# Attention on TensorE: the first group's transposes of the last step move between the second and third pass of this step's second-half scores

## The chip, the cores and the metric

The kernel runs on one core of one Trainium2 chip. Its five engines each follow a stream of instructions of their own and meet at semaphores: TensorE (PE) multiplies and transposes into PSUM, VectorE (DVE) and ScalarE (ACT) read PSUM and write SBUF, GpSimd (POOL) has little to do here, SyncE (SP) starts the transfers. The metric is the device time of one execution in microseconds: 2355.91 us before, the median of three runs from 2353.43 to 2357.88 us.

## The reference, cut to what matters

One inference step of two layers over 1024 sample tokens and 128 prompt tokens, width 1024. Layer 0 mixes tokens by a Fourier transform, layer 1 is differential attention; both are gated and added to the input, and a last norm closes. The change lies in the attention of the 1024 sample tokens, 8 heads, each with two sets of queries and keys of width 128 (the two halves) and values of width 256, over 1024 own and 128 cached keys:

```python
s = jnp.einsum('bqhcd,bkhcd->cbhqk', qi, k).astype(jnp.float32) * scale
p = jax.nn.softmax(s, axis=-1)
a = (p[0] - lam * p[1]).astype(v.dtype)
return jnp.einsum('bhqk,bkhv->bqhv', a, v)
...
o = rms_norm(o, subln) * (1.0 - lam_init)
return gated_out(o.reshape(b, n, D_INNER), g, w_out)
```

## The kernel before, in words

The stages run one after another: modulation, the gate projection and Fourier mixing of layer 0, an output projection, the projections of layer 1, attention (`attention`, from L1817), the second output projection and the last norm. Only the order of PE in attention changes.

A step of attention is one head and one tile of 128 queries: 8 heads times 8 tiles are 64 steps. Products are taken in three passes over numbers split into a high and a low part (high times high, high times low, low times high). `scores` (L1934) computes one half of a step: three passes of three matmuls (L1951), 128 queries against 384 keys each, into PSUM banks 0 to 2 for the first half and 3 to 5 for the second. It can call a function between its second and third pass (`turn_between`). The semaphore `score` rises after the third pass.

DVE takes the maximum of a half over its three banks (`maximum`, L2088); ACT takes the exponential with its sum, into SBUF (`exponential`, L2027). When both halves are there DVE forms the factor of the second (`weigh`, L2108 and L2110) and adds that half to the first (`combine`, L2120).

The combined 128 x 1152 weights are transposed on PE in three groups of 4, 4 and 1 tiles (`turn`, L1965), all into the one PSUM bank TURN. After each group ACT writes the high part (`high_half`, L2036) and DVE the low part (`low_half`, L2098); only then may the next group go into the bank. `turn(.., 0)` also waits for `combined`. `apply` (L1984) multiplies a group with the values: 12, 12 and 3 matmuls. Then come the norm of the head's output (`mean_square`, L2046 to L2052, and `normalise`, L2059, on ACT, `scale_factor`, L2129, on DVE), two transposes of it on PE (`turn_o`, L1995) and the gate on DVE (`gate`, L2141, for whose first use the gate tensor `g` must have come in from memory). `apply(.., 0)` of the next step waits for `gated`.

The steps are interleaved by hand. One turn of the loop is called a rotation (`rotate`, on each engine, unrolled by `rotations`, L1876); in it, `now` is this step, `ahead` the next, `back` the last and `back2` the one before. Each engine has a written order and works strictly through it:

- PE: second-half scores of `now`, `turn` 0 of `back`, first-half scores of `ahead` (with `turn_o` of `back2` between its second and third pass), `turn` 1, `apply` 0, `turn` 2, `apply` 1, `apply` 2 of `back`.
- DVE: `scale_factor` of `back2`, `maximum` of the second half of `now`, `low_half` 0 of `back`, `gate` of `back2`, `weigh` of `now`, `low_half` 1 of `back`, `maximum` of the first half of `ahead`, `low_half` 2 of `back`, `combine` of `now`.
- ACT: `mean_square` and `normalise` of `back2`, `high_half` 0 of `back`, `exponential` of the second half of `now`, `high_half` 1 and 2 of `back`, `exponential` of the first half of `ahead`.

Rotation 0 has no `back`; in the last rotations there is no `now`. So 63 rotations hold both a second-half score and a `turn` 0. SP loads queries, keys, values and gates of the heads from its own queue; no wait of it is touched.

Of the kernel before, what the change touches and what calls it, by code (L numbers as in the profile page):

```python
# [47 lines left out]
def passes(w_hi, w_lo, x_hi, x_lo):  # L48

    return ((w_hi, x_hi), (w_hi, x_lo), (w_lo, x_hi))  # L50
# [1766 lines left out]
def attention(nc, sh, keys_in, v_d, past_v, g_d, y_d, ahead):  # L1817
# [8 lines left out]
    with ExitStack() as ctx:  # L1826
# [49 lines left out]
        def rotations(eng, rotate):  # L1876

            for pair in range(H // 2):  # L1880
                last = pair == H // 2 - 1
                for m in range(0 if pair == 0 else 2, STEPS + 2):
                    rotate(pair, m, last)

        def step(i, m, last):

            if m < 0 or (last and m >= STEPS):
                return None
            return i + m // STEPS, m % STEPS
# [3 lines left out]
        @block.sync  # L1893
        def _(sp):
            def load_values(n, s):

                for part, v in enumerate((v_hi, v_lo)):
                    values = v[:, s].bitcast(F32)
                    sp.dma_start(values[:, 0:QT, :], v_d[part][n][:, 0:QT]).then_inc(v_in[s], 16)
                    sp.dma_start(values[:, QT, :], past_v[part][n]).then_inc(v_in[s], 16)  # L1900

            def load_g(n, s):
                sp.dma_start(g[:, s], g_d[n][:, :, 0:NS]).then_inc(g_in[s], 16)

            def store(n, s):
                sp.wait_ge(gated, QT * n + QT + 1)
                sp.dma_start(y_d[n][:, :, 0:NS], g[:, s]).then_inc(y_out[s], 16)

            load_values(0, 0)
            for half in range(2):  # L1910
                keys_in.load(sp, 1, 1, half)
            load_g(0, 0)
            load_values(1, 1)
            load_g(1, 1)
            for semaphore, count in sh.values_stored:
                sp.wait_ge(semaphore, count)
            with sp.Fori(0, H // 2 - 1) as i:
                for s in range(2):
                    sp.wait_ge(av_done, QT * (2 * i + s + 1))
                    for half in range(2):  # L1920
                        keys_in.load(sp, 2 * i + 2 + s, s, half)
                    load_values(2 * i + 2 + s, s)
                    store(2 * i + s, s)
                    sp.wait_ge(y_out[s], 16 * i + 16)
                    load_g(2 * i + 2 + s, s)
            ahead(sp)
            for s in range(2):
                store(H - 2 + s, s)
            sh.heads_stored = [(y_out[s], 16 * H // 2) for s in range(2)]

        @block.tensor
        def _(pe):

            def scores(at_step, half, turn_between=None):  # L1934
                if at_step is None:
                    if turn_between is not None:
                        turn_between()
                    return
                i, m = at_step
                s, t = m // QT, m % QT  # L1940
                if t == 0:

                    pe.wait_ge(qk_in[s][half], 96 * i + 96)

                pe.wait_ge(expd, 2 * (STEPS * i + m) + half + 1)
                tok = slice(t * P, (t + 1) * P)
                for j, (a, x) in enumerate(passes(*(x[:, half, tok] for x in q[s]), *(x[:, half, :] for x in k[s]))):
                    if j == 2 and turn_between is not None:
                        turn_between()
                    for c in range(NCH):  # L1950
                        mm = pe.matmul(ps[:, 3 * half + c, 0:CH], a, x[:, c * CH:(c + 1) * CH],  # L1951
                                       start=(j == 0), stop=(j == 2))
                mm.then_inc(score, 1)

            def rotate(pair, m_, last):
                def turn(at_step, n):
                    if at_step is None:
                        return
                    i, m = at_step
                    if n == 0:  # L1960
                        pe.wait_ge(combined, STEPS * i + m + 1)

                    pe.wait_ge(at_lo_done, NG * (STEPS * i + m) + n + 1)
                    for j, kt in enumerate(GROUPS[n]):
                        mm = pe.transpose(ps[:, TURN, j * P:(j + 1) * P], e[:, m % 2, 0, kt * P:(kt + 1) * P], sh.ident[:, :])  # L1965
                    mm.then_inc(turned, 1)

                def apply(at_step, n):

                    if at_step is None:  # L1970
                        return
                    i, m = at_step
                    s = m // QT
                    if n == 0:
                        if m % QT == 0:
                            pe.wait_ge(v_in[s], 64 * i + 64)

                        pe.wait_ge(gated, STEPS * i + m + 1)

                    pe.wait_ge(at_lo_done, NG * (STEPS * i + m) + n + 2)  # L1980
                    for kt in GROUPS[n]:
                        for j, (a, x) in enumerate(passes(at_hi[:, kt, :], at_lo[:, kt, :],
                                                          v_hi[:, s, kt, :], v_lo[:, s, kt, :])):
                            mm = pe.matmul(ps[:, OB, 0:UC], a, x, start=(kt == 0 and j == 0),  # L1984
                                           stop=(kt == TT - 1 and j == 2))
                    if n == NG - 1:
                        mm.then_inc(av_done, 1)

                def turn_o(at_step):
                    if at_step is None:  # L1990
                        return
                    i, m = at_step
                    pe.wait_ge(on_done, STEPS * i + m + 1)
                    for h in range(2):
                        mm = pe.transpose(ps[:, OB, UC + h * P:UC + (h + 1) * P], on[:, m % 2, h * P:(h + 1) * P], sh.ident[:, :])  # L1995
                    mm.then_inc(o_turned, 1)

                now, ahead = step(pair, m_, last), step(pair, m_ + 1, last)
                back, back2 = step(pair, m_ - 1, False), step(pair, m_ - 2, False)
                if last and m_ > STEPS:  # L2000
                    back = None
                scores(now, 1)
                turn(back, 0)
                scores(ahead, 0, lambda: turn_o(back2))
                turn(back, 1)
                apply(back, 0)
                turn(back, 2)
                apply(back, 1)
                apply(back, 2)

            scores((0, 0), 0)
            rotations(pe, rotate)

        @block.scalar
# [385 lines left out]
```

## Time and profile before

| | |
|---|---|
| median of three runs | 2355.91 us |
| the profiled execution | 2359.92 us, its span 2357.6 us |
| mean granted clock of TensorE | 0.964 of full speed |
| PE, PE weight loads | 2204.4 us (94%), 2117.1 us (90%) |
| DVE, ACT | 1153.1 us (49%), 789.0 us (33%) |
| attention's scores, first and last start | 1602.0 and 2100.1 us into the span |

The busy time of PE counts a matmul from its start to a modelled end, and matmuls overlap, so short gaps between two of them don't show as idle. The weight loads (PEld) are separate rows; one stands before each matmul. The times in rows are us from the start of the span; in brackets stands how long the engine sat idle before the row and what ended that. Two DVE rows in direct succession overlap by up to 0.08 us.

### The profile page before, as it was taken

To read this page: it belongs to the slowest core of one execution; us is meant where nothing else is said; L and a number is where in the kernel's file an instruction comes from. 1 tells how busy PE (TensorE), PEld (TensorE's weight loads), DVE (VectorE), ACT (ScalarE), POOL (GpSimd) and SP (SyncE) were. 2 spreads that over 40 slices of the span, in tenths; PEclk is the share of its full clock that TensorE was granted. 3 is DMA by queue.
4 is the path that set the end of the run, shared out by engine and by line. 5 is a ranking of instruction groups with operands and counts; after the bars stand their busy time and mean duration, and the time that the engine had idled before them with its cause. 6 is when DMAs were issued, how large, how long until landed. Compare 5 with 4: busy or idle time off the path is not lost. (4 is left out here: it accounts for less than half of the span.)

```text
span 2357.6 us, 33328 instructions
## 1 busy us (share of the span) xinstructions
PE 2204.4 (94%) x13738; PEld 2117.1 (90%) x13738; DVE 1153.1 (49%) x1556; ACT 789.0 (33%) x1335; POOL 123.8 (5%) x52
## 2 busy tenths in 40 slices
PE   6799879987997899999999999998999999989995
PEld 2799857987997899999999999998999999979995
DVE  1874296275122744444431122225888888865113
ACT  2411043214111312112132133335676666663111
POOL 0300000000000212122100000000000000000000
PEclk9899989798998899999999999999999999999997
DMA  6573155177232354565642444435443333305224
GB/s 268 217 248 122 73 184 173 45 262 275 84 102 101 125 143 119 154 191 130 154 145 84 173 165 168 148 120 218 152 152 135 146 127 129 159 20 196 103 76 181
DMA packets 104255, 351.59 MB, mean 149 GB/s; under 512 B 12752, under 2 KB 36432, under 8 KB 93904
## 3 DMA queue, kind: packets, MB, share of 16 engines
q1 hardware_dynamic: 102992, 345.32, 42.5%
q10 hardware_dynamic: 1152, 4.72, 0.5%
q8 instruction: 79, 1.29, 0.2%
q14 instruction: 32, 0.26, 0.0%
HBM read 235.13 MB, written 114.82 MB: 148 GB/s over the span
## 5 line engine op out<-in xcount | busy, mean ns | idle before, releaser
L540 PE MATMUL p_ps<-p_h_hi,p_w_hi 128*128 128x384 f32 x1152 | 263.9, 336 | 16.3 <-DVE p_h_lo L685 16.3
L540 PE MATMUL p_ps<-p_h_lo,p_w_hi 128*128 128x384 f32 x1152 | 263.2, 336 | 0.0
L540 PE MATMUL p_ps<-p_h_hi,p_w_lo 128*128 128x384 f32 x1152 | 262.8, 335 | 0.0
L540 PEld LDWEIGHTS p_ps<-p_h_hi,p_w_hi 128*128 128x128 f32 x1152 | 206.8, 189 | 17.3 <-issue 13.4
L540 PEld LDWEIGHTS p_ps<-p_h_lo,p_w_hi 128*128 128x128 f32 x1152 | 207.0, 189 | 0.0
L540 PEld LDWEIGHTS p_ps<-p_h_hi,p_w_lo 128*128 128x128 f32 x1152 | 206.6, 189 | 0.0
L1691 PE MATMUL o_ps<-o_y_hi,o_w_hi 128*128 128x384 f32 x768 | 176.8, 338 | 28.0 <-DVE o_w_lo L1736 25.2
L1984 PE MATMUL a_ps<-a_v_hi,a_at_hi 128*128 128x256 f32 x576 | 174.2, 302 | 3.7 <-DVE a_g L2141 3.7
L2027 ACT ACTIVATE a_e<-a_ps,a_nmax 128x1152 f32<-128x1152 f32 x127 | 155.3, 1223 | 62.2 <-DVE a_nmax L2088 62.2
L1691 PE MATMUL o_ps<-o_y_lo,o_w_hi 128*128 128x384 f32 x768 | 175.8, 336 | 0.0
L1691 PE MATMUL o_ps<-o_y_hi,o_w_lo 128*128 128x384 f32 x768 | 175.3, 336 | 0.0
L2088 DVE TENSOR_REDUCE a_nmax<-a_ps 128x1 f32<-128x1152 f32 x127 | 171.8, 1353 | 0.5 <-PE a_ps L1951 0.5
L526 PE MATMUL p_ps<-p_w_hi,p_h_hi 128*128 128x256 f32 x576 | 164.6, 286 | 0.0
L1691 PEld LDWEIGHTS o_ps<-o_y_hi,o_w_hi 128*128 128x128 f32 x768 | 138.0, 190 | 29.6 <-DVE o_w_lo L1736 25.5
L1984 PE MATMUL a_ps<-a_v_lo,a_at_hi 128*128 128x256 f32 x576 | 163.5, 284 | 0.0
L1984 PE MATMUL a_ps<-a_v_hi,a_at_lo 128*128 128x256 f32 x576 | 163.2, 283 | 0.0
L526 PE MATMUL p_ps<-p_w_lo,p_h_hi 128*128 128x256 f32 x576 | 163.0, 283 | 0.0
L526 PE MATMUL p_ps<-p_w_hi,p_h_lo 128*128 128x256 f32 x576 | 163.0, 283 | 0.0
L748 DVE SCALAR_TENSOR_TENSOR p_xs<-p_ps,p_cs 128x1152 f32<-128x1152 f32 x64 | 83.8, 1351 | 145.2 <-PE p_ps L540 145.2
L634 ACT CAST p_cut_hi<-p_stage 128x1152 fp32r<-128x1152 f32 x32 | 37.2, 1163 | 334.9 <-POOL p_stage L801 334.9
L1691 PEld LDWEIGHTS o_ps<-o_y_lo,o_w_hi 128*128 128x128 f32 x768 | 138.3, 190 | 0.0
L1691 PEld LDWEIGHTS o_ps<-o_y_hi,o_w_lo 128*128 128x128 f32 x768 | 137.9, 189 | 0.0
(281 smaller groups left out, 4297.0 us busy)
## 6 DMA issues: line engine op xcount, KB each, us to landing
p_w_raw<-w_in_dram SPq DMA_DIRECT2D x40, 1024.0 KB, 6.6
g_dram<-p_stage SPq DMA_DIRECT2D x32, 576.0 KB, 3.0
f_w_raw<-w_u_dram SPq DMA_DIRECT2D x32, 512.0 KB, 3.6
o_w_raw<-w_out_dram SPq DMA_DIRECT2D x32, 512.0 KB, 4.1
f_g<-g_dram SPq DMA_DIRECT2D x8, 1152.0 KB, 7.7
y_dram<-f_y SPq DMA_DIRECT2D x8, 1152.0 KB, 5.3
x_dram<-o_x_new SPq DMA_DIRECT2D x16, 576.0 KB, 4.8
q_hi_dram<-p_cut_hi SPq DMA_DIRECT2D x32, 288.0 KB, 4.4
```

Source lines behind the costliest of these rows:

```text
L526: mm = pe.matmul(ps[:, 4 * p + at % 3, 0:UC], a, x, start=(d == 0 and j == 0), stop=(d == DT - 1 and j == 2))
L540: mm = pe.matmul(ps[:, 4 * b + c, 0:CH], a, x[:, c * CH:(c + 1) * CH], start=(d == 0 and j == 0), stop=(d == DT - 1 and j == 2))
L634: act.copy(cut_hi[:, b, :], stage[:, b, :]).then_inc(cut_hi_done, 1)
L748: op = dve.scalar_tensor_tensor(split3(xs[:, 2 * b + f, :]), banks(b), SCALE if k["name"] == "q" else 1.0, split3(cs[:, f, :]), ALU.mult, ...
L1691: mm = pe.matmul(ps[:, 4 * s + c, 0:CH], a, x[:, c * CH:(c + 1) * CH], start=(g == 0 and j == 0), stop=(g == ET - 1 and j == 2))
L1984: mm = pe.matmul(ps[:, OB, 0:UC], a, x, start=(kt == 0 and j == 0), stop=(kt == TT - 1 and j == 2))
L2027: act.activation(split3(e[:, m % 2, half, :]), ps[:, 3 * half:3 * half + 3, 0:CH], ACT.Exp, bias=nmax[:, m % 2, half:half + 1], scale=1.0, ...
L2088: dve.tensor_reduce(nmax[:, m % 2, half:half + 1], ps[:, 3 * half:3 * half + 3, 0:CH], AX.XY, ALU.max, negate=True).then_inc(maxed, 1)
```

## The change

Two calls of PE's order become one. `turn(back, 0)`, its two waits and four transposes included, no longer stands after all three passes of `scores(now, 1)` but is handed to it and called between its second and third pass. Where there is no `back` the call does nothing, and where there is no `now` it runs at the same place as before. The number of instructions on each engine, their shapes and all semaphores stay. The orders of DVE, ACT and SP stay.

```diff
                 if last and m_ > STEPS:
                     back = None
-                scores(now, 1)
-                turn(back, 0)
+                scores(now, 1, lambda: turn(back, 0))
                 scores(ahead, 0, lambda: turn_o(back2))
                 turn(back, 1)
                 apply(back, 0)
```

## Rows read from the trace of the kernel before

**Rows 1.** Stage table: stretch, length, busy time by engine, clock, DMA share, GB/s.

```profile
1640.00:2090.00 450.00, 450.00 (x3236) 428.17 (x3235) 364.91 (x578) 310.12 (x694) 0.00 (x0) 1.00 0.35 131
```

**Rows 2.** Waits of PE's weight loads, 1640 to 2090: total us, times, longest.

```profile
PEld a_ps L1965 <- DVE a_at_lo L2098: 10.2, 58, 0.2
```

**Rows 3.** Timeline of PE in one rotation: start, duration, instruction.

```profile
1802.71 0.69 PE L1951 MATMUL a_ps<-a_k_hi,a_q_hi 128*128 128x384 f32 x3
1803.23 0.68 PE L1951 MATMUL a_ps<-a_k_lo,a_q_hi 128*128 128x384 f32 x3
1803.75 0.68 PE L1951 MATMUL a_ps<-a_k_hi,a_q_lo 128*128 128x384 f32 x3
1804.28 0.60 PE L1965 MATMUL a_ps<-ident,a_e 128*128 128x128 f32 x4
1804.63 0.77 PE L1951 MATMUL a_ps<-a_k_hi,a_q_hi 128*128 128x384 f32 x3
1805.24 0.69 PE L1951 MATMUL a_ps<-a_k_lo,a_q_hi 128*128 128x384 f32 x3
...
1806.50 0.64 PE L1965 MATMUL a_ps<-ident,a_e 128*128 128x128 f32 x4
1806.90 0.36 PE L1984 MATMUL a_ps<-a_v_hi,a_at_hi 128*128 128x256 f32 x1
...
1808.55 0.33 PE L1965 MATMUL a_ps<-ident,a_e 128*128 128x128 f32 x1
...
1810.50 0.69 PE L1951 MATMUL a_ps<-a_k_hi,a_q_hi 128*128 128x384 f32 x3
```

**Rows 4.** The same rotation, weight loads of the second and third turn.

```profile
1806.48 0.42 PEld L1965 LDWEIGHTS a_ps<-ident,a_e 128*128 128x128 f32 x4
...
1808.55 0.14 PEld L1965 LDWEIGHTS a_ps<-ident,a_e 128*128 128x128 f32 x1 [0.17 <-DVE a_at_lo L2098]
```

**Rows 5.** The same rotation on VectorE.

```profile
1802.08 1.41 DVE L2120 SCALAR_TENSOR_TENSOR a_e<-a_e,a_ratio 128x1152 f32<-128x1152 f32 x1
1804.36 0.16 DVE L2129 TENSOR_TENSOR a_ofac<-a_orstd,a_linv 128x1 f32<-128x1 f32 x1 [0.87 <-ACT a_orstd L2052]
1804.47 1.36 DVE L2088 TENSOR_REDUCE a_nmax<-a_ps 128x1 f32<-128x1152 f32 x1
1805.75 0.68 DVE L2098 TENSOR_TENSOR a_at_lo<-a_ps,a_at_hi 128x512 fp32r<-128x512 f32 x1
...
1807.80 0.69 DVE L2098 TENSOR_TENSOR a_at_lo<-a_ps,a_at_hi 128x512 fp32r<-128x512 f32 x1
```

**Rows 6.** The same rotation on ScalarE.

```profile
1805.87 1.22 ACT L2027 ACTIVATE a_e<-a_ps,a_nmax 128x1152 f32<-128x1152 f32 x1 [0.37 <-DVE a_nmax L2088]
...
1807.18 0.59 ACT L2036 CAST a_at_hi<-a_ps 128x512 fp32r<-128x512 f32 x1
```

**Rows 7.** Timeline of rotation 3, where the maximum waits for PE.

```profile
1632.30 0.69 PE L1951 MATMUL a_ps<-a_k_hi,a_q_lo 128*128 128x384 f32 x3
...
1633.02 1.36 DVE L2088 TENSOR_REDUCE a_nmax<-a_ps 128x1 f32<-128x1152 f32 x1 [0.25 <-PE a_ps L1951]
```

**Rows 8.** Timeline of rotations 1 to 3 on VectorE and PE.

```profile
1611.08 1.35 DVE L2088 TENSOR_REDUCE a_nmax<-a_ps 128x1 f32<-128x1152 f32 x1
1611.22 0.66 PE L1965 MATMUL a_ps<-ident,a_e 128*128 128x128 f32 x4 [1.22 <-DVE a_e L2120]
...
1625.45 0.58 PE L1984 MATMUL a_ps<-a_v_hi,a_at_hi 128*128 128x256 f32 x1 [3.73 <-DVE a_g L2141]
...
1631.26 0.69 PE L1951 MATMUL a_ps<-a_k_hi,a_q_hi 128*128 128x384 f32 x3
```

**Rows 9.** PE's first matmul of attention, after a long idle.

```profile
1601.96 0.76 PE L1951 MATMUL a_ps<-a_k_hi,a_q_hi 128*128 128x384 f32 x3 [2.89 <-ACTq L2016]
```

**Rows 10.** Stage table of two stretches of 1 us, columns as in the first group.

```profile
1601.00:1602.00 1.00, 0.04 (x1) 0.07 (x1) 0.00 (x0) 0.02 (x1) 0.00 (x0) 1.00 1.03 418
1624.00:1625.00 1.00, 0.00 (x0) 0.00 (x0) 0.03 (x1) 0.00 (x0) 0.00 (x0) 0.50 1.11 459
```

## The prediction

> **What bounds the kernel now.** I read the views in this order: the stage table of attention, the list of waits, and the timeline of one rotation, engine by engine. The stage table is to be read with care: between 1640 and 2090 us PE is busy for 450.00 of 450.00 us at the full 2.4 GHz, DVE for 364.91 and ACT for 310.12 [rows 1]. That looks as if PE alone set the pace, in which case its order would not matter. The waits say otherwise: 58 times, once in each rotation of this stretch, PE's weight load of a turn waits for a low half on DVE, 10.2 us in total or 0.18 us each [rows 2]. So the rotation of 7.79 us (1810.50 less 1802.71, [rows 3]) is not the sum of PE's work; something is closed by that wait.
>
> Following it back through one rotation gives a ring. (a) The third pass of the second-half scores starts at 1803.75 and ends at 1804.43 [rows 3]. (b) The maximum of that half starts at 1804.47, and the low half of group 0 follows at once at 1805.75 [rows 5]. (c) The exponential has waited 0.37 us for this maximum and starts at 1805.87; the high half of group 1 follows on ACT at 1807.18 [rows 6]. (d) The low half of group 1 runs from 1807.80 to 1808.49 [rows 5]. (e) The third turn has waited 0.17 us for it and starts at 1808.55 [rows 4]. (f) Two groups are applied, and 1.95 us later, at 1810.50, the next second-half scores start [rows 3]; their third pass ends 1.72 us after that, as in (a). The pieces are 4.12 us from (a) to (e), 1.95 and 1.72, in sum 7.79: the whole rotation, with no slack left in it.
>
> One link needs a second look. The maximum could be set by the scale factor before it on DVE, which runs from 1804.36 to 1804.52 after a wait of 0.87 us for ACT [rows 5], and not by the scores. Both are ready within hundredths of a microsecond. In rotation 3 the maximum certainly waited for PE (0.25 us idle): there it starts at 1633.02, 0.03 us after the modelled end of the third pass at 1632.99 [rows 7]. Here the distance is 0.04 us. At best, then, the scores have 0.04 us to spare; anything that delays them further delays the ring.
>
> **The change part by part.** No instruction is added or removed. Four transposes, with their two waits, go from behind the third pass to before it.
>
> What they cost inside the ring: from the start of the four transposes to the next matmul are 0.35 us (1804.28 to 1804.63), and the pass after them takes 0.61 instead of 0.52 us (1804.63 to 1805.24, against 1802.71 to 1803.23) [rows 3]. Both now lie between the second pass and the end of the third: 0.35 + 0.09 = 0.44 us. From the start of the scores to their end it becomes 0.52 + 0.52 + 0.35 + 0.77 = 2.16 instead of 1.72 us. Before, the same 0.44 us lay behind the end of the scores, beside the 1.36 us maximum, and cost the ring nothing.
>
> What the new place saves: the passes of the first half run without the lengthened one, so PE reaches the second turn as early as before, 3.78 us after the start of the scores instead of 3.79. But this turn waits for the low half of group 0, which on DVE stands directly behind the maximum. That low half ends at 1806.43, and the turn's weights load at 1806.48, 0.02 us before its matmul, so it is already only just in time [rows 4, 5]. With the maximum 0.44 us later the second turn waits some 0.44 us. The third turn still waits its 0.17 us, since the low half of group 1 shifts with the maximum too. So the earlier transposes, and the earlier high half of group 0 on ACT, buy nothing: next in line on DVE is the maximum, which became later.
>
> The wait that moves along: the first turn needs the combined weights, which end at 1803.49 [rows 5]. It would now start where the third pass did, at 1803.75 [rows 3]: 0.26 us to spare, taken as no cost. Queued behind it on PE now is the third pass, so a late combine would hold back the ring. `at_lo_done` is raised before the combine on the same engine. SP's queue is not passed.
>
> Bounds for a rotation: at least the 0.35 us of the transposes less the 0.04 us that the scores may have to spare, 0.31; at most 0.44 and another 0.05 if the weights of the first turn are not loaded in advance, as for the second turn (0.40 us from its start to the next matmul, [rows 3]), so 0.49. I take 0.44, since every part of it stands in rows of this very sequence.
>
> How many: 63 rotations hold both. Rotations 1 and 2 come before an idle time of 3.73 us in which PE waits for the gate tensor from memory [rows 8]; what they lose goes into it. In rotation 1 the turn waits until 1611.22 for the combine. The third pass then starts at 1611.57, its end and the maximum come at 1612.4 instead of 1611.08, 1.3 us later [rows 8]; with rotation 2 that is about 1.8 us, less than 3.73. Left are 61 x 0.44 = 26.8 us.
>
> A gain at the same place: the 3.73 us shrink to about 1.9. During them the clock fell to 1.2 GHz, 0.50 of full [rows 10], and the work from there to the next scores took 1631.26 - 1625.45 = 5.81 us [rows 8] against 1810.50 - 1806.90 = 3.60 us in the ring [rows 3]. After an idle time of 2.89 us at the start of attention the clock was still full [rows 9, 10]. The shorter idle time is nearer to that, so I take the clock to stay up: 2.2 us back, between 0 and 2.2.
>
> Sum: +26.8 - 2.2 = +24.6 us. All durations come from the profiled execution of 2359.92 us (span 2357.6 and 2.3 around it), which would become 2384.5. It lies 4.0 us above the median of 2355.91 us, to which I add the same amount: 2380.5 us.
>
> **The rivals.**
>
> *The order is neutral (same time).* If PE's instructions set the pace and the wait of 0.18 us were incidental, moving four of them would do nothing: 2355.9 us. For it speaks the busy time [rows 1]; against it that the wait returns 58 times at one length and that the ring adds up to 7.79 without slack. The Trainium skill ("Perfetto Trace Analysis", Identifying the Most-Contended Engine) warns that matmul busy time misleads because matmuls are pipelined, and has weight-load time judge the headroom. Here that is 428.17 of 450.00 us, 95%, which by that rule makes PE the contended engine and this rival the likely case; the trace agrees on the first half, as the 0.17 us gap is invisible in PE's busy time. Chance 0.05.
>
> *Faster.* If the turn's own chain decided (first turn, high half 0, low half 0, second turn), transposes 0.52 us earlier would let the second and third turn start earlier and remove the 0.18 us wait: 61 x 0.18 = 11.0 us, 2344.9. For it: the second turn is only just in time. Against: the low half of group 0 starts directly at the end of the maximum, 1805.75 to 1805.83 [rows 5], so it waits in DVE's order and not for the transposes. Chance 0.04.
>
> *Slower still.* If the combine is seen by PE after 1803.75 of this rotation's clock, the third pass waits for it. Combine, maximum of the first half and low half of group 1 hang on one DVE order, so the wait would return in every rotation. It decides from 0.26 us of delay on; as much again would be 61 x 0.26 = 15.9 us, 2396.4. Nothing in the rows is that late; chance 0.06.
>
> **How the numbers follow.** The forecast has the remaining 0.85. Its own range is 61 x 0.31 - 2.2 = +16.7 to 61 x 0.49 = +29.9, that is 2372.6 to 2385.8; with 2 us on each side for the spread of the runs (2353.43 to 2357.88), 2370.6 to 2387.8. I widen the top to 2391 for part of the last rival. A change under 0.2%, 4.7 us, can't be told from none. Slower: 0.85 + 0.06 = 0.91; same 0.05; faster 0.04.
>
> **What would show it.** After the change the rotation should be 8.23 us from second-half scores to second-half scores. The maximum should show a new wait for PE of about 0.4 us in each rotation, behind a scale factor that ends as early as before. The waits of turns for low halves should rise from 0.18 to about 0.6 us a rotation, at the second turn 0.44 and at the third still 0.17; the first turn should show none. The idle time before the first gated apply should fall to about 1.9 us with no half-clock stretch behind it. The prediction is wrong if the rotation stays at 7.79 us, if the maximum still starts 1.76 us after the scores do, or if the first turn waits for the combine.

## The result, and the profile after

The changed kernel takes 2381.09 us (median of four runs, 2379.67 to 2383.03) against 2355.49 us of the kernel before beside it: slower by 25.6 us, ratio 1.0111 with a 95% interval from 1.0097 to 1.0125. Forecast were 2380.5 us. The profiled execution took 2383.03 us, its span is 2380.7. Lines behind the edit are one number lower than before (the maximum is L2087 now).

The stage table of attention, the stretch of [rows 1] (columns as there):

```profile
1640.00:2090.00 450.00, 435.37 (x3064) 404.87 (x3062) 348.50 (x548) 294.19 (x656) 0.00 (x0) 1.00 0.35 131
```

PE runs 3064 matmuls where it ran 3236 in the same 450 us, and its idle time has become visible: 14.6 us of gaps that no overlapping matmul covers. DVE and ACT have slowed down with it, to 348.50 and 294.19 us; no engine has taken over as the busy one. Of the waits of that stretch, two rows (us in total, times, longest):

```profile
PEld a_ps L1965 <- DVE a_at_lo L2097: 41.7, 110, 0.6
DVE a_nmax L2087 <- PE a_ps L1951: 21.6, 54, 0.4
```

The last row did not exist before: in each rotation the maximum now waits 0.40 us for the scores. The first was 10.2 us in 58 waits [rows 2]; it now stands twice in a rotation. One rotation on PE, to be laid beside [rows 3]:

```profile
1809.19 0.69 PE L1951 MATMUL a_ps<-a_k_hi,a_q_hi 128*128 128x384 f32 x3
1809.72 0.68 PE L1951 MATMUL a_ps<-a_k_lo,a_q_hi 128*128 128x384 f32 x3
1810.24 0.60 PE L1965 MATMUL a_ps<-ident,a_e 128*128 128x128 f32 x4
1810.59 0.77 PE L1951 MATMUL a_ps<-a_k_hi,a_q_lo 128*128 128x384 f32 x3
1811.20 0.68 PE L1951 MATMUL a_ps<-a_k_hi,a_q_hi 128*128 128x384 f32 x3
...
1813.41 0.66 PE L1965 MATMUL a_ps<-ident,a_e 128*128 128x128 f32 x4 [0.27 <-DVE a_at_lo L2097]
...
1817.42 0.69 PE L1951 MATMUL a_ps<-a_k_hi,a_q_hi 128*128 128x384 f32 x3
```

From scores to scores it is 8.23 us instead of 7.79. The transposes take 0.35 us and the pass behind them 0.61, as before at their old place. The weight loads of the second and third turn in it, where [rows 4] stood:

```profile
1813.41 0.42 PEld L1965 LDWEIGHTS a_ps<-ident,a_e 128*128 128x128 f32 x4 [0.58 <-DVE a_at_lo L2097]
...
1815.47 0.14 PEld L1965 LDWEIGHTS a_ps<-ident,a_e 128*128 128x128 f32 x1 [0.18 <-DVE a_at_lo L2097]
```

The same rotation on VectorE and on ScalarE, for [rows 5] and [rows 6]:

```profile
1808.56 1.41 DVE L2119 SCALAR_TENSOR_TENSOR a_e<-a_e,a_ratio 128x1152 f32<-128x1152 f32 x1
1810.84 0.16 DVE L2128 TENSOR_TENSOR a_ofac<-a_orstd,a_linv 128x1 f32<-128x1 f32 x1 [0.87 <-ACT a_orstd L2051]
1811.40 1.36 DVE L2087 TENSOR_REDUCE a_nmax<-a_ps 128x1 f32<-128x1152 f32 x1 [0.40 <-PE a_ps L1951]
1812.68 0.68 DVE L2097 TENSOR_TENSOR a_at_lo<-a_ps,a_at_hi 128x512 fp32r<-128x512 f32 x1
...
1814.72 0.69 DVE L2097 TENSOR_TENSOR a_at_lo<-a_ps,a_at_hi 128x512 fp32r<-128x512 f32 x1
```

```profile
1812.79 1.22 ACT L2026 ACTIVATE a_e<-a_ps,a_nmax 128x1152 f32<-128x1152 f32 x1 [0.80 <-DVE a_nmax L2087]
...
1814.11 0.59 ACT L2035 CAST a_at_hi<-a_ps 128x512 fp32r<-128x512 f32 x1
```

The scale factor comes 1.65 us after the start of the scores, as before; the maximum comes 2.21 instead of 1.76 us after it, and from the maximum on every distance is the old one (3.32 to the low half of group 1, 3.33 before). Last, the start of attention, on PE and in the stage table, for [rows 8] and [rows 10]:

```profile
1624.62 0.38 PE L1984 MATMUL a_ps<-a_v_hi,a_at_hi 128*128 128x256 f32 x1 [2.10 <-DVE a_g L2140]
...
1628.06 0.69 PE L1951 MATMUL a_ps<-a_k_hi,a_q_hi 128*128 128x384 f32 x3
```

```profile
1624.00:1625.00 1.00, 0.38 (x3) 0.38 (x4) 0.82 (x4) 0.00 (x0) 0.00 (x0) 1.00 0.95 402
```

The idle time is 2.10 instead of 3.73 us, the clock stays at full, and from there to the next scores PE needs 3.44 instead of 5.81 us.

### The profile page after: what moved, and what is told of

Its sections match the earlier page's. It is cut to its first block and busy times, and to the rows that moved or that the text cites. A ratio compares the mean times of both kernels' runs of the same rounds, so it can differ in the third digit from the quotient of the medians.

```text
span 2380.7 us, 33328 instructions
## 1 busy us (share of the span) xinstructions
PE 2209.4 (93%) x13738; PEld 2111.7 (89%) x13738; DVE 1155.6 (49%) x1556; ACT 789.7 (33%) x1335; POOL 122.9 (5%) x52
## 5 line engine op out<-in xcount | busy, mean ns | idle before, releaser
L2087 DVE TENSOR_REDUCE a_nmax<-a_ps 128x1 f32<-128x1152 f32 x127 | 171.8, 1353 | 26.5 <-PE a_ps L1951 26.5
L1691 PEld LDWEIGHTS o_ps<-o_y_hi,o_w_hi 128*128 128x128 f32 x768 | 137.8, 190 | 28.2 <-DVE o_w_lo L1736 24.7
```

Source lines behind the costliest of these rows:

```text
L1691: mm = pe.matmul(ps[:, 4 * s + c, 0:CH], a, x[:, c * CH:(c + 1) * CH], start=(g == 0 and j == 0), stop=(g == ET - 1 and j == 2))
L2087: dve.tensor_reduce(nmax[:, m % 2, half:half + 1], ps[:, 3 * half:3 * half + 3, 0:CH], AX.XY, ALU.max, negate=True).then_inc(maxed, 1)
```

## The experiments

The theory to be tested: a rotation is closed by a ring, third pass of the second-half scores, maximum, exponential, high and low half of group 1, third turn, two groups applied, next scores; what delays the end of these scores lengthens it, and the turn costs what it puts in front of that end. The rivals: the price lies in the turn's switching between matmuls and transposes, in a wait for the combine, or simply in PE's work and order. Eleven kernels were run; differences are to the median of the kernel before on the same chip, and the brackets behind a ratio hold its 95% interval.

**Half of the turn.** Two transposes before the third pass, two behind it (the comments explain; not shown: in `turn` the third argument picks the part):

```diff
-                scores(now, 1, lambda: turn(back, 0))
+                scores(now, 1, lambda: turn(back, 0, 0))   # tiles 0 and 1, with the waits
+                turn(back, 0, 1)                           # tiles 2 and 3, raises turned
```

> The changed kernel with only two of the first turn's four transposes between the second and third pass of the second-half scores, the other two behind the third. Ring theory (the price is how much later the end of these scores, and with it the maximum, comes): two transposes take 0.14 us as in turn_o, the pass behind them 0.09 more, so 0.23 us a rotation, 61 x 0.23 = 14.0, less 2.2 for the clock that stays up: +11.8 us on the kernel before, 2367.3; rotation 8.02 us. Switch theory (the price is the switch between matmuls and transposes inside the scores, whatever their number): as the change or more, +25 us, 2381. Combine theory (PE waits there for the combined weights): as the change, 2381.

Measured: 2368.19 against 2356.04 us, +12.2, ratio 1.0050 (1.0034 to 1.0067). Two rows of PE a rotation apart, and the maximum between them on DVE:

```profile
1800.74 0.69 PE L1951 MATMUL a_ps<-a_k_hi,a_q_hi 128*128 128x384 f32 x3
...
1808.76 0.69 PE L1951 MATMUL a_ps<-a_k_hi,a_q_hi 128*128 128x384 f32 x3
```

```profile
1802.73 1.36 DVE L2092 TENSOR_REDUCE a_nmax<-a_ps 128x1 f32<-128x1152 f32 x1 [0.19 <-PE a_ps L1951]
```

The rotation is 8.02 us and the maximum waits 0.19. PE's order has one stretch of transposes more than in the changed kernel, and the price is half: it follows the delay of the scores' end and not the switches.

**The turn one pass earlier.**

```diff
-                    if j == 2 and turn_between is not None:
+                    if j == behind and turn_between is not None:   # behind=1 for scores(now, 1)
```

> The changed kernel with the first turn one pass earlier, between the first and second pass. Ring theory with the combine as the next bound: the combined weights are seen 0.83 us after the start of the scores, so the turn starts at 0.85 and not at 0.52, and the scores end at 0.85 + 0.35 + 0.61 + 0.69 = 2.50 instead of 1.72 us: +0.78 a rotation, 61 x 0.78 - 2.2 = +45.4 us, 2401; rotation 8.57 us, and PE waits about 0.3 us for DVE's combine in each. If the combine were no bound even there: the scores end as late as in the changed kernel, +25.6 us, 2381, rotation 8.23 us.

Measured: 2404.15 us, +48.1 where 45.4 were expected, ratio 1.0200 (1.0183 to 1.0217). PE's first and second turns, and a row of the waits from 1640 to 2090:

```profile
1803.00 0.66 PE L1965 MATMUL a_ps<-ident,a_e 128*128 128x128 f32 x4 [0.25 <-DVE a_at_lo L2097]
...
1807.85 0.66 PE L1965 MATMUL a_ps<-ident,a_e 128*128 128x128 f32 x4 [0.15 <-DVE a_e L2119]
...
1811.60 0.66 PE L1965 MATMUL a_ps<-ident,a_e 128*128 128x128 f32 x4 [0.25 <-DVE a_at_lo L2097]
```

```profile
PEld a_ps L1965 <- DVE a_e L2119: 24.3, 52, 0.5
```

From second turn to second turn it is 8.60 us, 8.57 expected. Here the first turn does wait for the combine, 0.5 us at its weight load in each rotation, and the queued pass behind it waits too. In the changed kernel that wait has no row: the combine ends at 1809.97 and the turn starts at 1810.24. So the combine is a bound 0.3 us further on, not the cause of the measured 25.6 us.

**More work where PE waits, and where it does not.** Four transposes of the identity into unused columns, directly before the second turn, once in the changed kernel and once in the kernel before:

```diff
+                if back is not None:
+                    for _ in range(4):
+                        pe.transpose(ps[:, 0, CH:BANK], sh.ident[:, :], sh.ident[:, :])
                 turn(back, 1)
```

> The changed kernel with four more transposes (of the identity, into unused columns) directly before the second turn: 0.35 us more work for PE in each rotation. Ring theory: PE waits 0.41 us there anyway for the low half behind the maximum, so they are free: within 1.5 us of the changed kernel, 2381 to 2382.5, rotation 8.23 us, the wait at the second turn down to about 0.1 us. PE theory (the rotation is PE's work and its order): 62 x 0.35 = +21.7 us, 2402.8, rotation 8.58 us.

Measured: 2383.68 us, ratio 1.0116 (1.0099 to 1.0133), where the changed kernel alone has 1.0111. The time is 1.2 us above the stated bound, inside the interval; the rows are sharper. PE, and the wait from 1640 to 2090:

```profile
1801.63 0.60 PE L2006 MATMUL a_ps<-ident 128*128 128x128 f32 x4
1802.06 0.65 PE L1965 MATMUL a_ps<-ident,a_e 128*128 128x128 f32 x4
...
1810.30 0.64 PE L1965 MATMUL a_ps<-ident,a_e 128*128 128x128 f32 x4
```

```profile
PEld a_ps L1965 <- DVE a_at_lo L2100: 9.6, 54, 0.2
```

The rotation is 8.24 us, as without them; 0.43 us more work in each has eaten the wait at the second turn (turns waited for low halves 41.7 us in 110 waits in the changed kernel, 9.6 in 54 here) and cost nothing. PE's work does not set the pace here.

> The kernel before with the same four more transposes directly before the second turn. Ring theory: here the second turn has no wait; its end (1807.14) and that of the exponential (1807.18) reach ScalarE's high half of group 1 together, so 0.35 us more before this turn goes into the ring by its other branch: +0.31 to +0.35 a rotation, 61 x 0.33 = +20 us, 2373 to 2377, rotation 8.12 us. PE theory: +21.7 us, 2377, the same. If only the branch over the maximum counted: 0.17 us of slack at the third turn at least, +0 to +11 us, 2356 to 2367.

Measured: 2378.46 us, +22.4, ratio 1.0093 (1.0073 to 1.0112), a little more than expected. PE and DVE:

```profile
1801.20 0.60 PE L1965 MATMUL a_ps<-ident,a_e 128*128 128x128 f32 x4
...
1808.95 0.60 PE L2007 MATMUL a_ps<-ident 128*128 128x128 f32 x4
1809.39 0.60 PE L1965 MATMUL a_ps<-ident,a_e 128*128 128x128 f32 x4
```

```profile
1802.45 0.69 DVE L2101 TENSOR_TENSOR a_at_lo<-a_ps,a_at_hi 128x512 fp32r<-128x512 f32 x1 [0.53 <-ACT a_at_hi L2039]
```

The rotation is 8.19 us here, 8.19 and 8.21 in alternation over the stretch. The four took 0.44 us to the next turn and not 0.35; less 0.04 of slack that is 0.40 us, and the rotation grew by 0.40 to 0.42. The low half of group 1 now waits 0.53 us for the high half, behind a maximum without a wait: the same instructions that are free in the changed kernel are paid almost in full in the kernel before. That excludes a branch over the maximum alone. It does not tell the ring from PE's work; the run before it does.

**The first pass taken out of the ring.** In the changed kernel the first pass of the next second-half scores goes before the third turn (not shown: `scores` does the passes in `only`, and the first pass of the first step stands ahead of the loop):

```diff
-                scores(now, 1, lambda: turn(back, 0))
+                scores(now, 1, lambda: turn(back, 0), (1, 2))
...
+                scores(ahead, 1, only=(0,))
                 turn(back, 2)
```

> The changed kernel with the first pass of the next second-half scores moved up, to before the third turn, where PE waits. Ring theory: the scores then end 0.52 us sooner behind the third turn, so their ring could take the 0.44 us; the next one is VectorE's own order, low half 1, maximum of the first half, low half 2, combine (3.54 us), then first turn, third pass (0.35 + 0.77), maximum and on to low half 1 again (0.04 + 3.33): 8.03 us. Rotation 8.03 to 8.06, 61 x 0.25 = +15 us on the kernel before, less 0 to 2.2 for the clock at the start: 2369 to 2371. If the price lay in the place of the turn in PE's order or in its switch and not in when the scores end: as the changed kernel, 8.23 us, 2381.

Measured: 2372.57 against 2356.47 us, +16.1, ratio 1.0072 (1.0057 to 1.0086), 1.6 us above the expected range. PE, and the combine on DVE:

```profile
1801.12 0.69 PE L1954 MATMUL a_ps<-a_k_hi,a_q_hi 128*128 128x384 f32 x3
...
1803.54 0.69 PE L1954 MATMUL a_ps<-a_k_lo,a_q_hi 128*128 128x384 f32 x3
1804.07 0.63 PE L1969 MATMUL a_ps<-ident,a_e 128*128 128x128 f32 x4
...
1809.20 0.69 PE L1954 MATMUL a_ps<-a_k_hi,a_q_hi 128*128 128x384 f32 x3
```

```profile
1802.57 1.41 DVE L2125 SCALAR_TENSOR_TENSOR a_e<-a_e,a_ratio 128x1152 f32<-128x1152 f32 x1
```

The rotation is 8.08 us: the turn stands where it stood, but a third of its price is gone because the scores end sooner. The combine ends at 1803.98 and the turn follows at 1804.07; but PE itself, 0.52 us behind the start of its second pass, is there only at 1804.06. So the ring over the combine (8.03 to 8.06 us expected) and one over PE's own order, from second turn to second turn, now close together, and which of them holds the 8.08 us is not shown.

**The two other rings of the kernel before.** First the early pass alone, with the turn behind all passes as in the kernel before, then the scale factor on ScalarE alone (not shown: its function on VectorE goes), then both:

```diff
+                    act.wait_ge(rooted, n)
+                    act.activation(ofac[:, s:s + 1], orstd[:, s:s + 1], ACT.Identity,
+                                   scale=linv[:, s, 0:1]).then_inc(factor, 1)
...
-                scale_factor(back2)
```

> The kernel before with the first pass of the next second-half scores before the third turn. Ring theory with a second ring of the same length: low half 1, maximum, exponential, mean square, scale factor (4.35 us on VectorE and ScalarE alone), then the maximum and on to low half 1 (0.08 to 0.11 + 3.33) make 7.76 to 7.79 us without PE, so the rotation stays: -2 to 0 us, 2354 to 2356. If only the ring through PE counted, the rotation would fall to PE's work, 7.62 us: -10 us, 2346.

Measured: 2357.75 us, ratio 1.0003 (0.9994 to 1.0011). On DVE the maximum now follows the scale factor at once:

```profile
1802.25 0.16 DVE L2135 TENSOR_TENSOR a_ofac<-a_orstd,a_linv 128x1 f32<-128x1 f32 x1 [0.92 <-ACT a_orstd L2058]
1802.33 1.35 DVE L2094 TENSOR_REDUCE a_nmax<-a_ps 128x1 f32<-128x1152 f32 x1
```

The distance is 0.08 us instead of 0.11, and the rotation is still 7.79 us (the next such maximum starts at 1810.12): the second ring, without PE, is as long as the first.

> The kernel before with the scale factor on ScalarE instead of VectorE, so that the maximum of the second half no longer stands behind it. Ring theory: the maximum was set by the end of the scores, so nothing changes: rotation 7.78 to 7.79, -1 to +1 us, 2355 to 2357. If the maximum was set by the scale factor (the other reading of the tie): 0.03 to 0.17 us less a rotation, up to -10 us, and the changed kernel's price would then not be the end of the scores.

Measured: 2357.34 us, ratio 1.0008 (0.9999 to 1.0016). Two maxima of second halves, one rotation apart:

```profile
1800.66 1.36 DVE L2091 TENSOR_REDUCE a_nmax<-a_ps 128x1 f32<-128x1152 f32 x1 [0.99 <-PE a_ps L1951]
...
1808.46 1.36 DVE L2091 TENSOR_REDUCE a_nmax<-a_ps 128x1 f32<-128x1152 f32 x1 [0.99 <-PE a_ps L1951]
```

With the scale factor away from DVE nothing stands before the maximum, and it starts no sooner: it waits 0.99 us for the scores, stands 0.72 us behind the start of their third pass as before, and the rotation is 7.80 us. That answers the tie of the prediction: the end of the scores alone holds the maximum where it was. The scale factor alone would hold it there too, to within 0.03 us, as the run with the early pass shows.

> Both of the two edits before on the kernel before: first pass early, scale factor on ScalarE. Ring theory: with both rings opened PE's work of 7.62 us is the floor; the high half of group 0 behind the later normalising comes next, at about 7.72 us: 61 x 0.07 to 61 x 0.17 = -4 to -10 us, 2346 to 2352. If one of the two edits alone had brought all there is, as that one.

Measured: 2355.42 us, -1.1, ratio 0.9994 (0.9985 to 1.0003): the expected 4 to 10 us did not come. Second-half maxima on DVE with the low half of group 0 behind the first, then the high half of that group on ACT and the second turn on PE:

```profile
1801.16 1.36 DVE L2097 TENSOR_REDUCE a_nmax<-a_ps 128x1 f32<-128x1152 f32 x1 [0.80 <-PE a_ps L1954]
1802.58 0.69 DVE L2107 TENSOR_TENSOR a_at_lo<-a_ps,a_at_hi 128x512 fp32r<-128x512 f32 x1
...
1808.92 1.36 DVE L2097 TENSOR_REDUCE a_nmax<-a_ps 128x1 f32<-128x1152 f32 x1 [0.80 <-PE a_ps L1954]
```

```profile
1801.97 0.58 ACT L2042 CAST a_at_hi<-a_ps 128x512 fp32r<-128x512 f32 x1
...
1803.33 0.66 PE L1969 MATMUL a_ps<-ident,a_e 128*128 128x128 f32 x4
```

The rotation fell only to 7.76 us. The low half starts 0.06 us after the end of the maximum (1802.52), where in direct succession it started 0.08 us before it [rows 5]. What it follows is the high half, which ends at 1802.55 and on ACT stands directly behind the normalising; the second turn follows the low half's end at 1803.27. So a third ring, through ScalarE's own order from second turn to second turn, is only 0.03 us shorter than the other two.

**The start of attention.** The first gate tensor loaded ahead of the second head's queries and keys, in both kernels and with the two edits above:

```diff
             load_values(0, 0)
+            load_g(0, 0)
             for half in range(2):
                 keys_in.load(sp, 1, 1, half)
-            load_g(0, 0)
```

> The kernel before with the first head's gate tensor loaded ahead of the second head's queries and keys. It should come some 5 us sooner, so that PE no longer idles 3.73 us in rotation 2 and its clock stays full: -3.7 - 2.2 = -5.9 us if the profiled execution is typical, -3 to -6 us, 2350 to 2353. This is also the base for the next run, in which nothing at the start covers the change.

> The changed kernel with the gate tensor loaded first. If the first two rotations' loss went into the wait for the gate tensor and the clock gave 2.2 us back, then without that wait the change costs its full price against the run with the gate first: 63 x 0.44 + 0.9 (rotation 1, where the turn waits longer for the combine) = 28.6 us, where 24 to 26 stood with the wait: 2379 to 2381. If the wait and the clock covered nothing: 25 us as before.

> Gate tensor first, first pass early and scale factor on ScalarE, on the kernel before. The two rings are opened as in the run with both (rotation 7.77 us, 0.026 less: -1.6 us), and the wait at the start goes: -4.5 to -7.5 us on the kernel before, 2349 to 2352. If the gains hide each other: as the better of the two alone, 2350 to 2354.

Measured: 2353.52, 2381.11 and 2352.39 us against 2355.73 us of the kernel before, ratios 0.9990 (0.9981 to 0.9999), 1.0110 (1.0094 to 1.0125) and 0.9984 (0.9975 to 0.9993). The wait for the gate tensor is gone in all three. It brought the kernel before 2.2 us, less than the expected 3 to 6, though the interval reaches to 4.5; in the changed kernel no gain shows. Between the first two, where nothing covers the first rotations, the change costs 27.6 us by the medians, where it was 25.6 in the result; the intervals are wider than that difference. The traces are sharper. First scores and last second-half maximum of the changed kernel of the result, of the kernel before with the gate first, and of the changed kernel with the gate first:

```profile
1601.12 0.76 PE L1951 MATMUL a_ps<-a_k_hi,a_q_hi 128*128 128x384 f32 x3 [2.89 <-ACTq L2015]
2124.27 1.36 DVE L2087 TENSOR_REDUCE a_nmax<-a_ps 128x1 f32<-128x1152 f32 x1 [0.40 <-PE a_ps L1951]
```

```profile
1599.43 0.77 PE L1951 MATMUL a_ps<-a_k_hi,a_q_hi 128*128 128x384 f32 x3 [2.89 <-ACTq L2016]
2093.76 1.36 DVE L2088 TENSOR_REDUCE a_nmax<-a_ps 128x1 f32<-128x1152 f32 x1
```

```profile
1597.69 1.21 PE L1951 MATMUL a_ps<-a_k_hi,a_q_hi 128*128 128x384 f32 x3 [2.89 <-ACTq L2015]
2120.20 1.36 DVE L2087 TENSOR_REDUCE a_nmax<-a_ps 128x1 f32<-128x1152 f32 x1 [0.41 <-PE a_ps L1951]
```

With the gate first that is 494.33 and 522.51 us, 28.2 more by the change (28.6 expected). In the pair of the result it is 498.66 (1601.96 [rows 9] to 2100.62) and 523.15 us, 24.5 more. So in these executions the start covers some 3.7 us. The third kernel has the lowest median here, 3.3 us below the kernel before where 4.5 to 7.5 were expected; 2.2 of them the gate tensor brings alone.

## Why the prediction was right, point by point

- *The ring and its price.* 0.44 us a rotation was forecast and 8.23 - 7.79 = 0.44 measured. Half the turn cost 0.23, a turn one pass earlier 0.81 (0.78 expected), in the order of the scores' end each time.
- *Count.* 61 x 0.44 = 26.8 us. From the first scores after the wait for the gate tensor (1628.06 after, 1631.26 before) to the last maximum it is 496.21 against 469.36 us, 26.85 more; nothing else separates the two kernels there.
- *The tie at the maximum.* 0.04 us to spare at best. The maximum moved by 0.45 us from the start of the scores, and the run with the scale factor on ScalarE shows that the scores alone had held it.
- *The second turn.* A wait of 0.44 us was forecast. From the start of the scores to this turn it is 1813.41 - 1809.19 = 4.22 us instead of 3.79, 0.43 later. Its weight load stood idle longer, 0.58 us, so the waits of both turns are 41.7 us in some 55 rotations, 0.76 each, and not the 0.6 of the forecast. The padded run shows that this wait is a consequence and not the price.
- *The first turn.* No wait for the combine, 0.27 us to spare where 0.26 was read off.
- *The idle time at the start* was 2.10 us against "about 1.9". The loss of the first two rotations went into it whole: from the first scores to the first gated apply it is 23.50 us after (1601.12 to 1624.62) and 23.49 before. But the 3.73 us were those of one execution: with the same order on PE the wait is 2.32 us in the run with the scale factor on ScalarE.
- *The clock: right in the profiled pair, but the reason was not good.* The step took "the clock to stay up", since an idle time of 2.89 us had left it at full. That was one execution, and as the last section shows, it can't be read from the length of an idle time. The -2.2 us came out as 3.44 - 5.81 = -2.4 in the profiled pair. The step held by luck, and little hung on it because the term is small.
- *The sum.* Attention grew by 24.5 us in the profiled pair, 24.6 were forecast. The forecast met the median within 0.6 us, and that closeness is luck: the whole profiled executions lie 23.1 us apart and the medians 25.6, in runs that spread by some 2 us to either side.

The neutral rival fell with the result, and its premise, that PE's instructions set the pace, with the padded run: PE's weight loads rose to 431.60 of 450 us there at an unchanged rotation:

```profile
1640.00:2090.00 450.00, 450.00 (x3280) 431.60 (x3279) 347.90 (x546) 293.97 (x658) 0.00 (x0) 1.00 0.35 131
```

The Trainium skill ("Perfetto Trace Analysis", Identifying the Most-Contended Engine) has MFU, the matmul work done over the peak, and the share of weight-load time judge TensorE's headroom. Here that share is 90% in the changed kernel and 96% in the padded one at the same rotation, so in this stage it does not tell what bounds it.

## What to carry to other kernels

In an interleaved loop of several engines, follow the one wait that returns in every turn of the loop around until it closes, add up its pieces, and compare with the period: an instruction inside that ring costs its duration less what slack there is (0.40 of 0.44 us in the padded kernel before), the same instruction at a wait is free up to the length of the wait. Before moving work earlier on an engine, ask whose end it is put in front of; the consumer that got its data sooner here stood behind another instruction in its own engine's order. Where several rings are equally long, opening one brings nothing, and a busy share near 100% of one engine does not show any of them.

## What the runs showed of the hardware that was not expected

The idle time of PE before its first scores, 2.89 to 2.90 us, is the same in all thirteen profiled executions. Behind it the granted clock stayed at full in the two of the result, and fell to 0.50, the 1.2 GHz level, within the next 2 us in the eleven of the experiments. Behind the wait for the gate tensor it stayed full after 2.10 us idle in the changed kernel, and fell after 2.07 us in the run with the early pass. One stretch of each from the stage tables, the half turn at its first scores and the early pass behind its wait:

```profile
1598.00:1599.00 1.00, 1.00 (x4) 1.00 (x4) 0.00 (x0) 0.62 (x1) 0.00 (x0) 0.50 0.96 318
```

```profile
1626.00:1628.00 2.00, 2.00 (x10) 1.90 (x9) 0.41 (x3) 0.55 (x2) 0.00 (x0) 0.50 0.98 407
```

Where the first scores ran slowly, the later wait for the gate tensor is shorter: 2.32 us in the run with the scale factor on ScalarE, whose order on PE is that of the kernel before, where it was 3.73. What decides between the two levels at equal idle time stays open.
